# Eleven of the 128-row gathers of the expert stage cut into 120 and 8 rows, in a two-block layer stack on one core

## The chip, the core and the metric

The kernel runs on one core of one Trainium2 chip. The core has five engines that run side by side: TensorE (PE, matmuls), VectorE (DVE), ScalarE (ACT), GpSimd (POOL) and SyncE (SP). Data comes from HBM into the on-chip memory through 16 DMA engines that all queues of the core share. The metric is the device time of the whole kernel in microseconds (us). Three runs of the kernel before gave 3064.83, 3064.99 and 3065.25 us, a median of 3064.99 us.

## What is computed

The reference runs two blocks of two layers each on 256 tokens of width 1024. The first block (feed-forward, delta rule, window attention, memory attention) isn't touched by the change. Each layer of the second block ends in an expert stage, and this is where the change lies:

```python
def peer_ffn(xn, wq, subkeys, u_tab, v_tab):      # 8 heads, 16 experts for each head and token
    ...
    top_s, top_i = lax.top_k(sc, PEER_TOPK)
    ...
    best, ci = lax.top_k(cand, PEER_TOPK)
    ...
    idx = i1 * PEER_N_KEYS + i2                   # number of an expert, of 16384
    g = jax.nn.softmax(best, axis=-1)
    ...
        act = jax.nn.gelu(jnp.einsum('ckd,cd->ck', u_tab[ic], xc), approximate=False)
        return jnp.einsum('ck,ckd->cd', (gc * act).astype(v_tab.dtype), v_tab[ic])
```

Each token picks 8 x 16 = 128 experts of its own. For every one of them a row of `u_tab` and a row of `v_tab`, 1024 float32 numbers each, must be read: the dot product of the token with the first gives the weight with which the second is added to the token's output.

## The kernel before, in words

The tokens lie in two tiles (`TT = 2`) of 128, one token in each partition. The two tables are stored side by side, so that an expert is one piece of 2 x 1024 float32 = 8 KB in `table_uv`. A layer has `GATHERS` = 8 heads x 2 tiles x 16 choices = 256 gathers, numbered n = 0 to 255. Gather n belongs to head n // 32, tile n // 16 % 2 and choice k = n % 16, and it fetches 128 experts, one for each token of the tile: 1 MB. The sixteen gathers of a head and tile are a group, i = n // 16, so a layer has sixteen groups.

- GpSimd issues the gathers in order, in `gpsimd` (L3621 to L3647). Before each it waits for the use of its place to end (`v_used`, L3636), and at k = 0 for the expert numbers of the group (`idx_ready`, L3626). A gather is one indirect DMA (L3641): the numbers are read from `idx[:, h % 2, tt, k]`, one in each partition, and each partition receives its row. The last three gathers of a layer (`APART` = 253 and on) are fetched as two halves (L3644, L3646).
- There are twelve places for rows: eight in `arena` (`SLOTS`) and the four of the weight ring `ring` (`RING2`). Each place has a semaphore, `row_loaded[place]`, to which each gather adds 16. `_places` plans beforehand which gather goes where (`PLACE`), how many have been there before (`PLACE_USE`), and which gather must have been used up (`ROW_AHEAD`).
- VectorE waits in `product` (L3530) for `row_loaded` to reach 16 x `PLACE_USE` and then forms the dot product of the first half of the row with the token (L3532). Between the products it finds the best experts of the next head and writes their numbers into `idx` (`numbers`, L3432, which adds one to `idx_ready`).
- ScalarE applies the gelu (L3081), multiplies by the softmax weight (L3098) and puts the result on the diagonal of a 128x128 matrix (L3101).
- TensorE multiplies this matrix with the second half of the row and sums over all gathers in PSUM (`weighed_row`, L2823). Its end (`v_used`) frees the place. Beside it TensorE forms the queries and scores of the heads to come (L2768, L2742), and near the end of the first layer some projections of the next.
- SyncE issues the loads of weights. Its queue is written out in `sync`: a loop over the slabs of both layers. At slab `S_DQ` of the second layer it waits until the rows of the first are used (L2412, L2413), and after the loop it waits for the output (L2451) and stores it (L2453).

Two queues issue the DMAs of this stage, then: GpSimd the gathers, one after the other, and SyncE the slabs of the next layer once the places come free. An indirect DMA over 128 partitions leaves 128 packets of 8 KB and 16 semaphore words of 4 bytes in the trace.

Of the kernel before, what the change touches and what calls it, by code (L numbers as in the profile page):

```python
# [9 lines left out]
U32 = mybir.dt.uint32  # L10
# [4 lines left out]
P = 128  # L15
# [3 lines left out]
TT = T // P  # L19
DEPTH = 2  # L20
# [2022 lines left out]
GT = GROUP // P  # L2043
# [8 lines left out]
PEER_HEADS, KEYS, TOPK = 8, 128, 16  # L2052
# [21 lines left out]
RING2 = 4  # L2074
MEM2_AT, MEM2_T_AT = 10, 12
PER_HEAD = TT * TOPK
GATHERS = PEER_HEADS * PER_HEAD
SLOTS = 8
# [31 lines left out]


PLACE, PLACE_USE, ROW_AHEAD = _places()
DIAGS = 4


# [4 lines left out]
APART = GATHERS - 3  # L2120
# [47 lines left out]
def second_block(nc, stack, bank, x_tok, stream, params, mem_rows, consts, keys, ffn_rows, peer_uv, out, rows_by_dve, rows_by_pool,  # L2168
# [3 lines left out]
    with ExitStack() as ctx:  # L2172
        def sb(name, *shape, dt=F32):
            return ctx.enter_context(nc.sbuf_tensor(name, [P, *shape], dt))
# [58 lines left out]
        spad = sb("spad", GT, S_TAPS - 1 + T)  # L2233
        extra = sb("extra", 12 * P)
        more = sb("more", 24 * P)
        scv = sg.rearrange("p (a t) -> p a t", a=GT)
        subk = sq[:, :, :].rearrange("p c t -> p (c t)")

# [42 lines left out]
        def row_slot(l, n):  # L2281

            place = PLACE[l][n]
            if place < SLOTS:
                return rows[:, SLOT_AT[place]]
            return ring[:, place - SLOTS].rearrange("p b n -> p (b n)")
# [52 lines left out]
        ma_done, mt_done, mo_done = in_turn("ma_by_pe", 4, 4, 1)  # L2339
        ma_max, ma_ready = in_turn("ma_by_dve", 4, 1)  # L2340
        ma_exp, mt_copied = in_turn("ma_by_act", 8, 4)
        lam_sums = sig("lam_sums", 1)
        lam_exp = sig("lam_exp", 1)
        pool_ready = sig("pool_ready", 1)
        poolw_done, cmean_done, cvar_done, pw_done = in_turn("conv_by_pe", 1, 1, 1, 1)
        conv_ready, ccentered, cscaled = in_turn("conv_by_dve", 1, 1, GT)
        csq_ready, cstd, csilu = in_turn("conv_by_act", 1, 1, GT)
        cat_sq = sig("cat_sq", N_GROUPS)
        cat_ms = sig("cat_ms", N_GROUPS)
# [37 lines left out]
        def sync(sp):  # L2387
            def hold(l, h, *only):

                n = l * STREAM2 + HELD_SLAB + h  # L2390
                at = 0
                for i, part in enumerate(held[h]):
                    some = part.shape[1] * P
                    if not only or i in only:
                        sp.dma_start(part, in_blocks(stream[n, :, at:at + some])).then_inc(held_loaded, 16)
                    at += some

            def next_memory(l, s):
                sp.dma_start(memory_slab(s).rearrange("p b n -> p (b n)"), stream[l * STREAM2 + s]).then_inc(mem_loaded, 16)

            for n in range(RING2, DEPTH * SLABS2):
                l, u = n // SLABS2, n % SLABS2
                if l > 0 and u == S_MEMK:
                    sp.wait_ge(mt_done.sem, mt_done.at(l - 1, MA_HEADS))
                    next_memory(l, u)
                    continue
                if l > 0 and u == S_MEMV:
                    sp.wait_ge(mo_done.sem, mo_done.at(l - 1, 1))
                    next_memory(l, u)
                    continue  # L2410
                if u == S_DQ:
                    sp.wait_ge(u_used.sem, u_used.at(l - 1, GATHERS - 2))  # L2412
                    sp.wait_ge(v_used.sem, v_used.at(l - 1, MEM_ROWS_FROM))  # L2413
                if l > 0 and u == S_GATE:
                    sp.wait_ge(v_used.sem, v_used.at(l - 1, NO_RING_FROM))
                fetch(sp, n)
                if l > 0 and u == S_DK:
                    sp.wait_ge(held_done.sem, held_done.at(l - 1, PEER_HEADS - HELD_FROM))
                    sp.dma_start(cst[:, ALIBI:ALIBI + SLAB], consts[:, ALIBI:ALIBI + SLAB]).then_inc(in_loaded, 16)
                    sp.dma_start(prm[:, M_POOLW:M_COLS], params[l, :, M_POOLW:M_COLS]).then_inc(in_loaded, 16)  # L2420
                if u == S_DV:
                    hold(l, 4, 0)
                    hold(l, 2)
                if u == S_OUT:
                    sp.wait_ge(ds_biased.sem, ds_biased.at(l, 2 * DF_HEADS))
                    hold(l, 6)
                if u == S_OUT + 2:
                    sp.wait_ge(do_done.sem, do_done.at(l, 1))
                    sp.dma_start(last_out, stream[l * STREAM2 + LAST_OUT_SLAB]).then_inc(last_out_loaded, 16)
                    sp.wait_ge(ma_done.sem, ma_done.at(l, MA_HEADS))  # L2430
                    hold(l, 1)
                if u == S_OUT + 3:
                    sp.wait_ge(pool_ready.sem, pool_ready.at(l, 1))
                    sp.wait_ge(poolw_done.sem, poolw_done.at(l, 1))
                    hold(l, 4, 1)
                    hold(l, 5)
                    sp.wait_ge(do_done.sem, do_done.at(l, 1))
                    sp.wait_ge(mo_done.sem, mo_done.at(l, 1))
                    hold(l, 7)
                    sp.wait_ge(conv_ready.sem, conv_ready.at(l, 1))  # L2440
                    sp.wait_ge(short_ready.sem, short_ready.at(l, 1))
                    sp.wait_ge(cscaled.sem, cscaled.at(l, GT))
                    sp.wait_ge(pw_done.sem, pw_done.at(l, 1))
                    hold(l, 3)
                if u == S_OUT:
                    sp.wait_ge(slab_done.sem, slab_done.at(l, S_DV + 1))
                    sp.dma_start(wq0.rearrange("p b n -> p (b n)"),
                                 stream[l * STREAM2 + QUERY0_SLAB]).then_inc(wq0_loaded, 16)
            for tt in range(TT):
                for half in range(2):  # L2450
                    sp.wait_ge(x_done.sem, x_done.at(DEPTH - 1, 2 * tt + half + 1))  # L2451
                    part = slice(half * HALF, half * HALF + HALF)
                    sp.dma_start(out[tt, :, part], x_tok[:, tt, part]).then_inc(stored, 16)  # L2453
            sp.wait_ge(stored, 16 * 2 * TT)
# [729 lines left out]
        def vector(dve, step):  # L3184
# [27 lines left out]
            for l in range(DEPTH):  # L3212
# [314 lines left out]
                def product(n):  # L3527

                    tt, k = n // TOPK % TT, n % TOPK
                    dve.wait_ge(row_loaded[PLACE[l][n]], 16 * PLACE_USE[l][n])  # L3530
                    u = row_slot(l, n)[:, 0:D]
                    v.tensor_tensor_reduce(u, u, tok[:, tt, :], 1.0, 0.0, ALU.mult, ALU.add,  # L3532
                                           dots[:, tt, k:k + 1]).then_inc(u_used.sem, 1)
# [57 lines left out]
        def gpsimd(pool, step):  # L3591
# [3 lines left out]
            for l in range(DEPTH):  # L3595
# [25 lines left out]
                for n in range(GATHERS):  # L3621
                    h, tt, k = n // PER_HEAD, n // TOPK % TT, n % TOPK
                    if n == 1 or n == TOPK // 2:
                        passed(idx_ready, idx_ready.at(l, 2 if n == 1 else 3))
                    elif k == 0 and n > 0:
                        passed(idx_ready, idx_ready.at(l, h * TT + tt + 3))  # L3626
                    if ROW_AHEAD[l][n] < 0:
                        if l < DEPTH - 1 and PLACE[l][n] in MEM_PLACES:
                            passed(slab_done, slab_done.at(l + 1, MEM_PLACES.index(PLACE[l][n]) + 1))
                        elif PLACE[l][n] >= SLOTS:  # L3630
                            passed(slab_done, slab_done.at(l, S_OUT + (PLACE[l][n] - SLOTS - S_OUT) % RING2 + 1))
                        elif PLACE[l][n] in (CAT_SLOT, LAST_OUT_SLOT):
                            passed(out_done, out_done.at(l, 4))
                        elif PLACE[l][n] == QUERY0_SLOT:
                            passed(q0_done, q0_done.at(l, 3))
                    passed(v_used, v_used.at(l, ROW_AHEAD[l][n] + 1))  # L3636
                    if n == 0:
                        passed(idx_ready, idx_ready.at(l, 1))
                    number = bass.IndirectOffsetOnAxis(ap=idx[:, h % 2, tt, k:k + 1], axis=0)
                    if n < APART:  # L3640
                        g.indirect_dma_start(out=row_slot(l, n), out_offset=None, in_=peer_uv, in_offset=number  # L3641
                                             ).then_inc(row_loaded[PLACE[l][n]], 16)
                    else:
                        g.indirect_dma_start(out=row_slot(l, n)[:, 0:D], out_offset=None, in_=peer_uv, in_offset=number  # L3644
                                             ).then_inc(row_loaded[PLACE[l][n]], 16)
                        g.indirect_dma_start(out=row_slot(l, n)[:, D:2 * D], out_offset=None, in_=peer_uv, in_offset=number,  # L3646
                                             element_offset=D).then_inc(v_half_loaded[n - APART], 16)  # L3647
# [245 lines left out]
```

## Time and profile before

| | us |
|---|---|
| three runs, median (lowest to highest) | 3064.99 (3064.83 to 3065.25) |
| the profiled execution, its own time | 3063.82 |
| span of the profiled execution | 3062.0 |
| expert stage of the first layer (from the first gather's data to the last) | 1636 to 2284 |
| expert stage of the second layer | 2410 to 3056.5 |
| PE busy | 2882.4 (94%) |
| DVE busy | 2013.2 (66%) |
| ACT busy | 996.5 (33%) |
| POOL busy | 775.7 (25%) |

The page of the profile gives the busy time of each engine, the span in 40 equal slices, the DMA queues, the chain of work that ended last, and the costliest groups of instructions. The rows of the slices show two phases: up to slice 21 TensorE is busy all the time and the DMA engines about half of it; from slice 22 on the DMA engines are at 9 tenths or more in all but two slices and move 421 GB/s. Queue q0 is that of GpSimd, q1 that of SyncE, q10 that of ScalarE; q8 and q14 fetch instructions. The DMA share in the rows is the mean over the 16 DMA engines, so one engine alone is 1/16, or 0.06; overlapping packets can bring it slightly above 1.

### The profile page before, as it was taken

What the parts mean: (1) busy time and instruction counts of PE and PEld (TensorE: products, weight loads), DVE (VectorE), ACT (ScalarE), POOL (GpSimd) and SP (SyncE); (2) the same over time, 40 slices, a digit from 0 to 9 for tenths busy, and PEclk for the clock granted to TensorE, in tenths of its full rate; (3) what the DMA queues carried; (4) which work ended last, traced back from release to release, by engine and by line L of the source; (5) the groups of instructions that cost most, each with busy time, mean ns of one, the idle gap of its engine ahead of it and who ended that gap; (6) DMA issues with size and microseconds to landing.
All of it is one profiled execution on the core that took longest, in us unless ns stands there. A gap on an engine that the chain in (4) does not pass through costs nothing.

```text
span 3062.0 us, 38899 instructions
## 1 busy us (share of the span) xinstructions
PE 2882.4 (94%) x14668; PEld 1939.6 (63%) x14668; DVE 2013.2 (66%) x4446; ACT 996.5 (33%) x2628; POOL 775.7 (25%) x664
## 2 busy tenths in 40 slices
PE   8999999999999999999999988888989998888877
PEld 8957898895994899798685533333448553333322
DVE  7753664775774656477576866666656686666665
ACT  1112231110101324021264444444445454444443
POOL 0010340000001043000013544444421254444442
PEclk9999999999999999999999999999999999999999
DMA  6544324454454333455458999999995799999998
GB/s 237 179 172 136 114 103 138 176 182 165 166 186 165 131 111 111 139 202 221 148 215 328 421 421 421 422 421 422 421 384 204 295 421 421 422 421 422 421 421 360
DMA packets 119995, 831.69 MB, mean 272 GB/s; under 512 B 13440, under 2 KB 16000, under 8 KB 21376
## 3 DMA queue, kind: packets, MB, share of 16 engines
q0 software_dynamic: 74592, 536.90, 42.3%
q1 hardware_dynamic: 43632, 282.74, 26.1%
q10 hardware_dynamic: 1584, 9.56, 0.9%
q8 instruction: 116, 1.90, 0.2%
q14 instruction: 71, 0.58, 0.1%
HBM read 828.10 MB, written 1.05 MB: 271 GB/s over the span
## 4 chain that ended last, share of the span: by engine, by line
PE 68%; DMA 20%; ACT 5%; DVE 4%; issue 1%; POOL 0%; ACTq 0%; POOLq 0%; SPq 0%; DVEq 0%
DMA arena<-table_uv,idx 16%; PE bank L2823 13%; PE bank L531 12%; PE bank L591 9%; PE bank L430 6%; PE bank L518 5%; PE bank L760 4%; DMA ring<-table_uv,idx 4%; PE bank L2503 3%; PE bank L1024 3%; PE bank L2691 2%; ACT diag L3101 2%; PE bank L457 2%; DVE arena L3532 1%; PE bank L2538 1%
## 5 line engine op out<-in xcount | busy, mean ns | idle before, releaser
L2823 PE MATMUL bank<-arena,diag 128*128 128x512 f32 x1316 | 641.7, 613 | 99.5 <-ACT diag L3101 92.5
L3532 DVE CUSTOM_DVE_ANT_0 arena<-arena 128x1024 f32<-128x1024 f32 x330 | 403.3, 1225 | 231.6 <-DMA arena<-table_uv,idx 231.1
L3641 POOL DMA_INDIRECT arena<-table_uv,idx x324 | 356.8, 1101 | 580.5 <-PE bank L2823 399.0
L2823 PEld LDWEIGHTS bank<-arena,diag 128*128 128x128 f32 x1316 | 230.4, 190 | 419.9 <-ACT diag L3101 243.3
L2823 PE MATMUL bank<-ring,diag 128*128 128x512 f32 x728 | 358.0, 618 | 59.5 <-ACT diag L3101 57.3
L3081 ACT ACTIVATE dots<-dots 128x1 f32<-128x1 f32 x512 | 103.5, 202 | 639.2 <-DVE dots L3532 638.4
L3532 DVE CUSTOM_DVE_ANT_0 ring<-ring,arena 128x1024 f32<-128x1024 f32 x182 | 222.9, 1225 | 132.4 <-DMA ring<-table_uv,idx 132.3
L2823 PEld LDWEIGHTS bank<-ring,diag 128*128 128x128 f32 x728 | 129.1, 192 | 238.5 <-ACT diag L3101 140.7
L2034 POOL TENSOR_TENSOR x_tok<-arena,ktail 128x1024 f32<-128x1024 f32 (+1 forms) x10 | 22.6, 2259 | 1002.7 <-ACT arena L1053 1002.7
L3641 POOL DMA_INDIRECT ring<-table_uv,idx x182 | 204.8, 1125 | 237.8 <-PE bank L2823 224.7
L3101 ACT ACTIVATE diag<-cst,dots 128x128 f32<-128x128 f32 x504 | 202.4, 402 | 47.7 <-PE bank L2823 1.1
L518 PE MATMUL bank<-x,ring 128*128 128x128 f32 x1408 | 173.3, 277 | 9.8 <-DMA ring<-stream 9.4
L518 PEld LDWEIGHTS bank<-x,ring 128*128 128x128 f32 x1408 | 165.8, 194 | 11.4 <-issue 8.5
L430 PE MATMUL bank<-x,ring 128*128 128x256 f32 x768 | 167.1, 379 | 0.0
L430 PEld LDWEIGHTS bank<-x,ring 128*128 128x128 f32 x768 | 145.8, 190 | 21.1 <-issue 1.9
L3098 ACT ACTIVATE dots<-dots,soft 128x1 f32<-128x1 f32 x504 | 148.4, 294 | 16.2
L2503 PE MATMUL bank<-xn,ring 128*128 128x256 f32 x448 | 99.4, 380 | 0.0
L2503 PEld LDWEIGHTS bank<-xn,ring 128*128 128x128 f32 x448 | 84.8, 190 | 14.2 <-issue 3.2
L591 PE MATMUL bank<-ring,hid 128*128 128x512 f32 x184 | 86.7, 593 | 0.0
L2014 POOL TENSOR_TENSOR pad<-ring 128x512 f32<-128x512 f32 x12 | 15.2, 1268 | 251.3 <-DMA ring<-stream 197.2
L531 PE MATMUL bank<-Q,ring 128*128 128x128 f32 x528 | 70.0, 276 | 0.2
L531 PEld LDWEIGHTS bank<-Q,ring 128*128 128x128 f32 x528 | 64.3, 192 | 0.6 <-DVE X L1414 0.6
(747 smaller groups left out, 5008.8 us busy)
## 6 DMA issues: line engine op xcount, KB each, us to landing
ring<-stream SPq DMA_DIRECT2D x238, 1024.0 KB, 4.9
ktail<-ln_rows ACTq DMA_DIRECT2D x6, 1024.0 KB, 5.0
arena<-stream SPq DMA_DIRECT2D x6, 1024.0 KB, 9.4
arena<-table_uv,idx POOLq DMA_INDIRECT x336, 21.1
ring<-table_uv,idx POOLq DMA_INDIRECT x182, 20.8
arena<-mem_rows SPq DMA_DIRECT2D x2, 1024.0 KB, 10.3
more<-stream SPq DMA_DIRECT2D x2, 1024.0 KB, 8.6
cst<-stream SPq DMA_DIRECT2D x2, 1024.0 KB, 7.7
```

The costliest lines, as they stand in the source:

```text
L430: last = mm(out[:, half * T:half * T + T], w[:, half * KC + k, :], rhs[:, k, :], start=(k == 0), stop=(k == KC - 1))
L518: mm(out[:, lo:lo + P], w[:, at_k + k, :], x[:, at_k + k, 0:P], start=(k == 0), stop=(k == KC // 2 - 1))
L531: last = mm(out, weights[:, k, :], rhs[:, k, :], start=(k == 0), stop=(k == KC // 2 - 1))
L591: return mm(bank[W_ACC[i]][:, :], lhs, rhs, start=(w == 0), stop=(w == DOWN_SLABS - 1))
L760: last = mm(bank[b][:, n * P:n * P + P], weights[k], rhs[:, k, :], start=(k == 0), stop=(k == KC // 2 - 1))
L2503: last = mm(out_[:, half * T:half * T + T], w[:, half * KC + k, :], rhs[:, k, :], start=(k == 0), stop=(k == KC - 1))
L2823: last = mm(bank[4 + 2 * tt + half][:, :], diag[:, n % DIAGS, :], row_slot(l, n)[:, D + 512 * half:D + 512 * half + 512], start=(h == 0 an ...
L3081: value = fn(dots[:, tt, k:k + 1], dots[:, tt, k:k + 1], ACT.Gelu)
L3098: step.did(fn(dots[:, tt, k:k + 1], dots[:, tt, k:k + 1], ACT.Copy, scale=soft[:, h % 2, tt, k:k + 1]))
L3101: fn(diag[:, n % DIAGS, :], c_("ident"), ACT.Copy, scale=dots[:, tt, k:k + 1]).then_inc(diag_ready.sem, 1)
L3532: v.tensor_tensor_reduce(u, u, tok[:, tt, :], 1.0, 0.0, ALU.mult, ALU.add, dots[:, tt, k:k + 1]).then_inc(u_used.sem, 1)
L3641: g.indirect_dma_start(out=row_slot(l, n), out_offset=None, in_=peer_uv, in_offset=number).then_inc(row_loaded[PLACE[l][n]], 16)
```

## The change

In groups 2 to 12 of each layer the gather of choice k = 8 (n = 40, 56, ... 200) is issued as two indirect DMAs: one for partitions 0 to 119 and one for partitions 120 to 127. Both add 16 to the semaphore of the place, so `product` waits for sums that a new helper `_loaded` works out beforehand (`ROW_LOADED`, 32 for a parted gather). The second DMA reads its eight numbers from partitions 0 to 7 of a new tile `idx_last`. SyncE copies them there: `indices_of_last_tokens` issues eleven small DMAs for each layer, 8 partitions x 16 numbers (64 bytes) each, each after `idx_ready` of its group and after the copy before it has landed. GpSimd waits for the copy (`idx_moved`) between the two DMAs. For the first layer the copies stand in SyncE's queue ahead of its waits at `S_DQ`, for the second ahead of the output. One semaphore (`lam_sums`) is merged with another to make room for `idx_moved`.

```diff
+PARTED_GROUPS, PARTED_K = tuple(range(2, 13)), TOPK // 2
+PARTED = tuple(TOPK * i + PARTED_K for i in PARTED_GROUPS)
+MOST = 120
+ROW_BRINGS = [32 if n in PARTED else 16 for n in range(GATHERS)]
+def _loaded():
+
+    counts, at = [0] * (SLOTS + RING2), []
+    for l in range(DEPTH):
+        at.append([])
+        for n in range(GATHERS):
+            counts[PLACE[l][n]] += ROW_BRINGS[n]
+            at[l].append(counts[PLACE[l][n]])
+    return at
...
+        idx_last = sb("idx_last", 2, TT, TOPK, dt=U32)
...
-        lam_sums = sig("lam_sums", 1)
+        idx_moved = sig("idx_moved", 16 * len(PARTED))
...
-        conv_ready, ccentered, cscaled = in_turn("conv_by_dve", 1, 1, GT)
+        lam_sums, conv_ready, ccentered, cscaled = in_turn("conv_by_dve", 1, 1, 1, GT)
...
+            def indices_of_last_tokens(l):
+
+                for at, i in enumerate(PARTED_GROUPS):
+                    h, tt = i // TT, i % TT
+                    sp.wait_ge(idx_moved.sem, idx_moved.at(l, 16 * at))
+                    sp.wait_ge(idx_ready.sem, idx_ready.at(l, i + 3))
+                    sp.dma_start(idx_last[0:P - MOST, h % 2, tt, :], idx[MOST:P, h % 2, tt, :]).then_inc(idx_moved.sem, 16)
...
                 if u == S_DQ:
+                    indices_of_last_tokens(l - 1)
...
+            indices_of_last_tokens(DEPTH - 1)
...
-                    dve.wait_ge(row_loaded[PLACE[l][n]], 16 * PLACE_USE[l][n])
+                    dve.wait_ge(row_loaded[PLACE[l][n]], ROW_LOADED[l][n])
...
-                    if n < APART:
+                    if n in PARTED:
+                        most = bass.IndirectOffsetOnAxis(ap=idx[0:MOST, h % 2, tt, k:k + 1], axis=0)
+                        g.indirect_dma_start(out=row_slot(l, n)[0:MOST], out_offset=None, in_=peer_uv, in_offset=most
+                                             ).then_inc(row_loaded[PLACE[l][n]], 16)
+                        pool.wait_ge(idx_moved.sem, idx_moved.at(l, 16 * (PARTED.index(n) + 1)))
+                        others = bass.IndirectOffsetOnAxis(ap=idx_last[0:P - MOST, h % 2, tt, k:k + 1], axis=0)
+                        g.indirect_dma_start(out=row_slot(l, n)[MOST:P], out_offset=None, in_=peer_uv, in_offset=others
+                                             ).then_inc(row_loaded[PLACE[l][n]], 16)
+                    elif n < APART:
```

## Rows read from the trace of the kernel before

**Rows 1.** The page: queues (packets, MB, share of 16 engines), then shares of the last-ending chain.
```profile
q0 software_dynamic: 74592, 536.90, 42.3%
...
PE 68%; DMA 20%; ACT 5%; DVE 4%; issue 1%; POOL 0%; ACTq 0%; POOLq 0%; SPq 0%; DVEq 0%
```

**Rows 2.** Busy time by window, the two expert stages (window, us, engines, PEclk, DMA share, GB/s).
```profile
1636.00:2283.00 647.00, 573.88 (x1477) 254.81 (x1475) 450.55 (x1105) 291.97 (x867) 285.72 (x258) 0.99 1.01 418
2410.00:3057.00 647.00, 559.73 (x1402) 239.65 (x1400) 447.36 (x1094) 281.67 (x845) 285.04 (x258) 0.99 1.00 416
```

**Rows 3.** Waits for DMA: VectorE's products, whole span, by kind of place.
```profile
DVE arena L3532 <- DMA arena<-table_uv,idx: 231.1, 237, 2.2
DVE ring L3532 <- DMA ring<-table_uv,idx: 132.3, 136, 2.3
```

**Rows 4.** The same windows at the second stage's end, POOL alone (window, us, POOL, PEclk, DMA share, GB/s).
```profile
3040.00:3047.00 7.00, 0.00 (x0) 1.00 1.01 408
...
3047.00:3048.00 1.00, 0.00 (x0) 1.00 0.91 365
3048.00:3050.00 2.00, 0.00 (x0) 1.00 0.58 236
3050.00:3052.00 2.00, 0.00 (x0) 1.00 0.23 92
3052.00:3054.00 2.00, 0.00 (x0) 1.00 0.11 45
3054.00:3056.00 2.00, 0.00 (x0) 1.00 0.06 25
3056.00:3057.00 1.00, 0.00 (x0) 1.00 0.03 12
3057.00:3059.00 2.00, 0.00 (x0) 1.00 0.00 0
```

**Rows 5.** The chain that ended last, at the first stage's end and the second's (start, us).
```profile
2271.11 13.32 DMA arena<-table_uv,idx
...
3030.74 24.95 DMA arena<-table_uv,idx
```

**Rows 6.** DMA queues in the first stage (1636 to 2283): packets, MB, share.
```profile
q8 instruction: 12, 0.20, 0.1%
...
q14 instruction: 19, 0.16, 0.1%
```

**Rows 7.** GpSimd in order of time: the gather n = 40 of the first layer, and n = 41.
```profile
1724.75 0.93 POOL L3641 DMA_INDIRECT arena<-table_uv,idx  x1 [0.78 <-PE bank L2823]
1727.36 0.98 POOL L3641 DMA_INDIRECT arena<-table_uv,idx  x1 [1.68 <-PE bank L2823]
```

**Rows 8.** VectorE in order of time: the numbers of group 2 of the first layer.
```profile
1700.10 0.18 DVE L3432 SCALAR_TENSOR_TENSOR idx<-pick 128x16 uint32<-128x16 f32 x1
```

**Rows 9.** One line's instructions: second halves of split gathers (ns min/median/max), then gathers' landing, second stage.
```profile
L3646 POOL DMA_INDIRECT arena<-table_uv,idx x6: 942/978/1169, 2258.5 to 3032.0; - x6
...
DMA to landing us min/median/max: 6.8/25.2/27.4
```

**Rows 10.** Waits of SyncE's queue, and small or short DMAs to landing.
```profile
SPq L2453 <- DVE x_tok L3208: 642.7, 3, 642.2
SPq L2372 <- PE bank L2823: 633.4, 1, 633.4
...
memln<-mem_ln SPq DMA_DIRECT2D x1, 8.0 KB, 12.4
```

More of the change, by code:

```diff
@@ L2112 @@
 PLACE, PLACE_USE, ROW_AHEAD = _places()
+PARTED_GROUPS, PARTED_K = tuple(range(2, 13)), TOPK // 2
[10 more added lines that the diff above has]
+    return at
+ROW_LOADED = _loaded()
 DIAGS = 4
```

## The prediction

> **What bounds the kernel now.** I read the page first, then the busy time by window, then the waits, and last the end of the expert stage in windows of one and two microseconds. The page puts 20% of the last-ending chain on DMA [rows 1], and all of that lies in the two expert stages. In both stages the 16 DMA engines have a share of 1.01 and 1.00 over 647 us each, at 418 and 416 GB/s, while PE is busy for 574 and 560 us, DVE for 450 and 447, POOL for 286 and 285 [rows 2]. So neither compute engine nor GpSimd is the limit: the DMA engines are, from the first gather to the last. VectorE's waits say the same: 237 + 136 = 373 of its 512 products wait for their row, each for about 1 us [rows 3].
>
> A gather is 128 packets of 8 KB. 518 issues, 512 less the six split ones and two for each of those, times 144 packets give 74,592, which is the count of the queue [rows 1]; 144 is 128 rows and 16 semaphore words, so each of the 16 DMA engines moves 8 rows of a gather. Near 420 GB/s, 1.05 MB take 2.49 us, and **one row on one DMA engine takes 2.49 / 8 = 0.311 us**.
>
> The end of the second stage shows what else matters. Up to 3047 all engines work (share 1.01); then the share falls to 0.91, 0.58, 0.23, 0.11, 0.06, 0.03 and 0 [rows 4]. The engines don't finish together. 0.06 is one engine in 16: from 3054 on one engine works alone. In 3052 to 3054 the share 0.11 x 2 us x 16 is 3.5 us of engine time: 2.0 of the last one and 1.5 of the one before, which so ends at about 3053.5; 0.03 x 16 = 0.5 puts the end of the last at 3056.5. **The last DMA engine ends 3.0 us behind the second last.** Summed over the windows (0.91 + 1.16 + 0.46 + 0.22 + 0.12 + 0.03 = 2.90 us) the average engine ends at 3049.9, 6.6 us ahead of the last. At the end of both stages the chain stands on a gather's landing [rows 5], hence on the last engine. In the first stage the next layer's slabs hide the tail; I take the same 3.0 us. What makes one engine late the rows don't say outright; beside the gathers there are 12 + 19 fetches of instructions in the first stage, 0.1% + 0.1% of 16 engines, or 2 x 0.001 x 16 x 647 = 21 us of one engine's time [rows 6]. That is enough for 6.6 us if they are uneven.
>
> So the time of a stage is the work of its busiest DMA engine. What matters about the change is on which engines the rows of the eleven parted gathers fall.
>
> **The change part by part.**
> - Bytes: none are added. Eleven gathers in each layer, 11 x 8 = 88 rows in the second DMAs. 16 more semaphore words for each pair are of 4 bytes; one 1 MB gather carries as many now. Taken as nothing.
> - GpSimd: 22 more DMA issues, each at most as dear as the second half of a split gather, 0.98 us [rows 9], and at least nothing, in all 0 to 22 us of GpSimd. It has time: a row comes every 2.49 us, an issue takes 0.93, and before the gathers n = 40 and 41 it sat 0.78 and 1.68 us until TensorE freed a place [rows 7]. If the next gather is issued 1 us late, the engines' queues cover it, since a gather lands 25.2 us after its issue in the second stage [rows 9]: ten gathers' worth. Cost 0; without the cover it would be 22 x 1 = 22 us.
> - The new wait of GpSimd on `idx_moved`: behind it stand all later gathers, and VectorE for their rows. The numbers of group 2 are written at 1700.28 [rows 8], and n = 40 is issued at 1724.75 [rows 7], 24.5 us later. A copy of 64 bytes x 8 isn't in the trace; the nearest rows are SyncE's 8 KB load, 12.4 us to landing [rows 10], as the upper end, and nothing as the lower. I take 5 us, nearer the low end as the copy is small. All of it fits in the 24.5 us, and then 25 us of queued gathers cover again. Cost 0.
> - SyncE: it waits 633.4 us at L2372 through the first stage and 642.2 us at L2453 through the second [rows 10]. Its queue is empty then, and the copies stand ahead of these waits; groups 2 to 12 are over long before either ends. Cost 0.
> - VectorE: the same wait with another number; the merged semaphore changes no order. Cost 0.
> - What is left is **where 88 + 11 x 120 rows fall**. [...] No row of before shows a DMA of another shape than 128 partitions, so I bound it for the last engine, per layer: left out in all eleven pairs it loses 88 rows, 27.4 us; given one of the eight rows each time it gains 11 rows, 3.4 us. From above this is +3.4 us; from below it is not 27.4, since the second-last engine is next: 3.0 us, and never more than the 6.6 us of a perfect levelling.
>
> Which value? If the engine left out changes from pair to pair (each DMA beginning where the last ended), 88 extra rows over 16 engines are 5.5 each, and 11 of 16 engines are left out once: these come to 5.5 - 8 = -2.5 rows, -0.8 us; the other five to +5.5 rows, +1.7 us. For the last engine that is -0.8 with 11/16 and +1.7 with 5/16, about 0.0 on the mean for each layer; the second last, even at +1.7, still ends 1.3 us ahead of where the last ends now. Two layers: -1.6 to +3.4, likeliest near 0. I take this, as every gather so far has treated all engines alike, and expect 0.0 on 3064.99. On the profiled execution (3063.82 us, span 3062.0, 1.8 around it, 1.2 below the median) the sum is the same: no change.
>
> [...]
>
> **The rivals.**
> 1. *The engine left out is always the same, and it is the last one.* Then the last is 27.4 us ahead and the second last sets the end: 3.0 us earlier in each layer, 3064.99 - 6.0 = 3059.0. If the second last is one of the eight, it gets 3.4 us and the gain is gone (3.0 - 3.4 = -0.4). For: one engine alone is last [rows 4]. Against: 27.4 us is far more than the 3.0 to be won, and only one in 16 engines can be it. [...]
> 2. *Slower: the eight extra rows go to the same eight engines each time, and the last one is among them.* The place is the end of each stage; the price is 11 x 0.311 = 3.4 us per layer, 6.8 in all: 3071.8. It decides as soon as the last engine gets more rows than it loses; over 3.0 us of extra on the second last counts too. For: 8 of 16 engines are in it. Against: only if the order is fixed.
> 3. *The change doesn't move work at all*: 120 rows are cut in another way, or the last engine is neither left out nor in the eight. 3065.0.
> 4. *GpSimd stalls*, by a copy that lands later than 24.5 + 25 us after its numbers, or a DMA over 120 partitions that is built slowly. Each us over the cover costs a us, up to 22 times; 3075 or more.
> 5. *Every late engine is relieved by luck*: up to 6.6 us per layer, 3051.8.
>
> **How the numbers follow.** Turning start or nothing moved (main case and rival 3): 0.58, time 3065.0, its own range 3063.4 to 3068.4. Rival 1: 0.17. Rival 2: 0.17. Rival 4: 0.04. Rival 5: 0.04. A measurement of this kernel can tell about 0.2%, 6.1 us, from no change: bounds 3058.9 and 3071.1. Rival 1 ends just inside; I give a third of it (0.06) to faster, with rival 5 that is 0.10. Rival 2 ends just outside; 0.14 of it and rival 4 make 0.18 for slower. The rest, 0.72, is within. The range goes to the ends of rivals 1 and 2, 3059.0 to 3071.8; some 0.07 lies below and 0.08 above.
>
> **What would show it.** In the profile of the changed kernel: the fall of the DMA share at the end of the second stage. If the last 3 us at 0.06 are gone, the last engine was relieved; if they grow to about 6, rival 2 holds; with a turning start they stay within 2 us of 3.0. q0 should hold 22 x 16 = 352 packets more. GpSimd's waits on `idx_moved` should be below 1 us; if not, rival 4. VectorE's wait total should stay near 363 us. Wrong for certain I am if the stages' DMA share falls below 1.0 in the middle, where the parted gathers lie.

## The result, and the profile after

The changed kernel takes 3211.06 us (3206.61 to 3215.53 in four runs) against 3064.91 us of the kernel before (3063.99 to 3065.25): a ratio of 1.0478, 95% interval 1.0465 to 1.049. It is **146 us slower**, 6.6 us for each of the 22 parted gathers. The forecast was no change, with a range up to 3071.8 us.

The page of the changed kernel, its head, the slices of DMA, the busy share of the DMA queues and the last-ending chain:

```profile
span 3213.7 us, 38965 instructions
...
DMA  6543334554553333554589999999965999999998
GB/s 238 172 164 135 107 119 144 185 180 160 184 188 120 123 109 131 196 193 165 219 332 399 373 364 378 343 366 364 421 242 208 421 369 365 383 342 353 363 402 331
...
q0 software_dynamic: 75296, 536.91, 44.5%
...
PE 62%; DMA 27%; DVE 5%; ACT 5%; issue 1%; POOL 1%; ACTq 0%; SPq 0%; DVEq 0%; POOLq 0%
```

The DMA engines are as busy as before, nine tenths and more in both expert stages, but in most slices they move 340 to 380 GB/s in place of 421. The bytes of q0 are the same (536.91 MB against 536.90 in [rows 1]) and its packets took a larger share of the longer span. By stage, in windows from the first gather's data to the last, which answer to [rows 2] (window, us, busy time of PE, PEld, DVE, ACT and POOL, granted clock, DMA share, GB/s):

```profile
1636.00:2351.00 715.00, 592.74 (x1464) 263.23 (x1463) 446.77 (x1095) 289.76 (x860) 297.11 (x269) 0.94 1.00 376
2485.00:3208.00 723.00, 587.01 (x1400) 250.12 (x1399) 447.45 (x1093) 281.23 (x844) 295.77 (x269) 0.94 1.00 372
```

The share is 1.00 in both; the rate has fallen from 418 and 416 to 376 and 372 GB/s. So no DMA engine sits idle for want of work: the packets themselves take longer. The windows of 1 us around the first parted gather show where (n = 40 of the first layer; POOL alone, then clock, share, GB/s):

```profile
1737.00:1738.00 1.00, 0.47 (x1) 1.00 1.05 410
1738.00:1739.00 1.00, 0.46 (x1) 1.00 1.14 254
1739.00:1740.00 1.00, 0.00 (x0) 1.00 0.98 221
1740.00:1741.00 1.00, 0.54 (x1) 1.00 1.05 246
1741.00:1742.00 1.00, 0.40 (x1) 1.00 0.99 197
1742.00:1743.00 1.00, 0.00 (x1) 1.00 0.94 221
1743.00:1744.00 1.00, 1.00 (x1) 1.00 1.12 246
1744.00:1745.00 1.00, 0.75 (x1) 1.00 1.02 254
1745.00:1746.00 1.00, 0.00 (x0) 1.00 0.93 188
1746.00:1747.00 1.00, 0.00 (x0) 0.72 0.92 295
1747.00:1748.00 1.00, 0.22 (x1) 0.50 1.01 418
```

For nine microseconds the 16 engines together work at about half their rate. The nine windows from 1738 on moved 2,122 in place of 9 x 421 = 3,789 (GB/s times us); the difference is 4.0 us of full rate. The trace's records of single packets say the same: of the 259 packets of 8 KB that start in these nine microseconds only 11 take less than 0.34 us, and their median is 0.58 us; of the 462 in the same nine microseconds of the kernel before, all take 0.309 to 0.324 us. So nearly every packet is slow, those of the neighbouring gathers too. Over both stages, the time that the 8 KB packets take beyond 0.314 us each, divided by the 16 engines, is 134.6 us more than before, in an execution that is 151.7 us longer. This sum is called *slow packets* below.

GpSimd is no cause of it, as its instructions in order of time show (start, us, what, idle before it and by whom):

```profile
1724.77 0.98 POOL L3671 DMA_INDIRECT arena<-table_uv,idx  x1 [0.59 <-PE bank L2852]
1726.05 0.90 POOL L3675 DMA_INDIRECT arena<-table_uv,idx_last  x1 [0.30 <-DMA idx_last<-idx]
1727.36 1.01 POOL L3678 DMA_INDIRECT arena<-table_uv,idx  x1 [0.40 <-PE bank L2852]
```

The gather n = 40 is issued at 1724.77, as before [rows 7], its eight rows 1.3 us later, and n = 41 at 1727.36, to the hundredth where it was. And over the whole span, for the new tile `idx_last` (who waited: us, times):

```profile
DVE arena L3561: 53.1, 14
DVE ring L3561: 26.8, 8
POOL arena L3675: 0.3, 1
```

GpSimd waited for the copy of the numbers once, for 0.3 us, as far as the profile shows. VectorE waits for the 22 parted gathers 80 us in all, 3.6 us each, and the other waits of its products grew as well, from 231.1 and 132.3 us [rows 3] to these:

```profile
DVE arena L3561 <- DMA arena<-table_uv,idx: 280.0, 228, 4.7
DVE ring L3561 <- DMA ring<-table_uv,idx: 154.7, 127, 3.6
```

The forecast looked to the end of the second stage (POOL, clock, DMA share, GB/s):

```profile
3192.00:3194.00 2.00, 0.00 (x0) 1.00 0.69 281
3194.00:3196.00 2.00, 0.00 (x0) 1.00 0.25 102
...
3203.00:3204.00 1.00, 0.00 (x0) 1.00 0.12 49
3204.00:3205.00 1.00, 0.00 (x0) 1.00 0.06 25
3205.00:3208.00 3.00, 0.00 (x0) 1.00 0.06 26
3208.00:3209.00 1.00, 0.00 (x0) 1.00 0.01 4
```

One engine works alone for some 4 us, where it was 3.0, but the average engine now ends some 12.7 us before the last, where it was 6.6. The engines end further apart, and that is some 6 us of the second layer's loss.

### The profile page after: what moved, and what is told of

The parts are those of the page before. It is cut to its first block, busy times and chain, and to the rows that moved or that the text cites. A ratio compares the mean times of both kernels' runs of the same rounds, so it can differ in the third digit from the quotient of the medians.

```text
span 3213.7 us, 38965 instructions
## 1 busy us (share of the span) xinstructions
PE 2935.7 (91%) x14668; PEld 1959.5 (61%) x14668; DVE 2016.1 (63%) x4446; ACT 996.0 (31%) x2628; POOL 798.1 (25%) x686
## 3 DMA queue, kind: packets, MB, share of 16 engines
q0 software_dynamic: 75296, 536.91, 44.5%
## 4 chain that ended last, share of the span: by engine, by line
PE 62%; DMA 27%; DVE 5%; ACT 5%; issue 1%; POOL 1%; ACTq 0%; SPq 0%; DVEq 0%; POOLq 0%
PE bank L531 11%; DMA arena<-table_uv,idx 11%; DMA arena<-table_uv,idx_last 10%; PE bank L2852 9%; PE bank L591 8%; PE bank L430 6%; PE bank L518 4%; PE bank L760 4%; DMA ring<-table_uv,idx_last 4%; PE bank L2532 3%; PE bank L1024 3%; DMA ring<-table_uv,idx 2%; PE bank L2720 2%; PE bank L457 2%; DVE arena L3561 1%
## 5 line engine op out<-in xcount | busy, mean ns | idle before, releaser
L2852 PE MATMUL bank<-arena,diag 128*128 128x512 f32 x1316 | 679.4, 645 | 166.4 <-ACT diag L3130 160.7
L2852 PEld LDWEIGHTS bank<-arena,diag 128*128 128x128 f32 x1316 | 242.7, 199 | 505.5 <-ACT diag L3130 312.1
L3678 POOL DMA_INDIRECT arena<-table_uv,idx x310 | 338.1, 1091 | 655.2 <-PE bank L2852 480.2
L2852 PE MATMUL bank<-ring,diag 128*128 128x512 f32 x728 | 373.7, 642 | 90.8 <-ACT diag L3130 89.4
L3561 DVE CUSTOM_DVE_ANT_0 ring<-ring,arena 128x1024 f32<-128x1024 f32 x182 | 223.2, 1227 | 182.4 <-DMA ring<-table_uv,idx 154.7
L3678 POOL DMA_INDIRECT ring<-table_uv,idx x174 | 197.9, 1137 | 266.2 <-PE bank L2852 256.0
```

Source lines behind the costliest of these rows:

```text
L2852: last = mm(bank[4 + 2 * tt + half][:, :], diag[:, n % DIAGS, :], row_slot(l, n)[:, D + 512 * half:D + 512 * half + 512], start=(h == 0 an ...
```

## The experiments

The theory with which I began (A): the destinations count. A DMA whose rows go to some sets of partitions makes the packets slow while it is in flight, and one whose rows go to others doesn't. The sets that I tried and the prices that I expected come from a supposition of mine about which engine writes which partitions at the same time; no row names the engine or the partition of a packet, so the runs can show the effect and not its mechanism. Rivals were the small DMA itself (B), having two DMAs to a gather with a wait between them (C), and the number of engines that take part (D), which no row shows either. Each run is compared with runs of the kernel before on the same chip.

### One of the two DMAs alone

```diff
                     if n in PARTED:
...
-                        others = bass.IndirectOffsetOnAxis(ap=idx_last[0:P - MOST, h % 2, tt, k:k + 1], axis=0)
-                        g.indirect_dma_start(out=row_slot(l, n)[MOST:P], ...)
```

> Left out: in the eleven parted gathers of each layer the eight rows of partitions 120 to 127 are not fetched; the copies of the numbers and GpSimd's wait on them stay. [...] Theory B (the small DMA of eight rows is what holds everything up): at most 3065 us, less by the missing rows, 22 x 0.16 = 3 us. Theory C (two DMAs to a gather, or the wait on the copy, cost the time): the second issue is gone, so at most a third of the 146 us, below 3115 us.

Measured: 3200.2 us, ratio 1.0442 (1.0412 to 1.0472); for theory A I had expected 3190 to 3240 us. 135 us are there without the eight rows; with the missing 3.4 us added, **139 us, or 6.3 us for each DMA over 120 partitions**. B and C fall. The slow packets make 126.0 us of it, up to 0.9 us for a packet in the nine microseconds from 1738 on. The other way round, with the DMA over 120 partitions taken out:

```diff
-                        most = bass.IndirectOffsetOnAxis(ap=idx[0:MOST, h % 2, tt, k:k + 1], axis=0)
-                        g.indirect_dma_start(out=row_slot(l, n)[0:MOST], ...)
```

> Left out: in the eleven parted gathers of each layer the rows of partitions 0 to 119 are not fetched; only the DMA over the last eight partitions is issued. The missing rows are worth 22 x 2.33 = 51 us. [...] Theory B: as slow as the whole change but for the missing rows, 3211 - 51 = 3160 us. Theory C: 3065 - 51 = 3014 us, with nothing on top.

Measured: 3032.3 us (two executions, 3028.9 and 3035.7), ratio 0.9894 (0.9865 to 0.9923), within the 3030 to 3045 us that I had expected for theory A. 3064.8 - 51.3 = 3013.5 would be free of cost; 18.8 us are left over, 0.86 us for each DMA of eight rows. It is a small part of the price, and what it adds on top of the other, 146 - 139 = 7 us in all, lies within the intervals.

### Two DMAs over all partitions

```diff
-                        g.indirect_dma_start(out=row_slot(l, n)[0:MOST], ..., in_offset=most)
+                        g.indirect_dma_start(out=row_slot(l, n)[:, 0:D], ..., in_offset=number)
                         pool.wait_ge(idx_moved.sem, idx_moved.at(l, 16 * (PARTED.index(n) + 1)))
-                        g.indirect_dma_start(out=row_slot(l, n)[MOST:P], ..., in_offset=others)
+                        g.indirect_dma_start(out=row_slot(l, n)[:, D:2 * D], ..., in_offset=number, element_offset=D)
```

> Nothing is left out: the same eleven gathers of each layer are parted by bytes, two DMAs over all 128 partitions with half a row each, with the copies and the wait on them kept. Theories A and B: no DMA has an odd shape, so 3065 us, at most 3 us more. Theory C (two DMAs and the wait): 3150 to 3211 us.

Measured: 3066.1 us in eight runs, ratio 1.0005 (0.9994 to 1.0016). The second issue, the wait, SyncE's copies and 22 x 144 more packets (128 half rows and 16 semaphore words each) cost at most 5 us together and likely 1. These were the steps of my forecast that I had put at nothing, and they are nothing.

### Two DMAs over 64 partitions each, and still slow

```diff
-MOST = 120
+MOST = 64
```

> [...] Theory B: 3065 us.

Measured: 3204.7 us, ratio 1.0457 (1.0426 to 1.0487), 6.4 us for each pair. Nothing is left out here: both DMAs together fetch the whole gather. I had expected 3065 us for theories B and D, and 3120 to 3210 for theory A. By the packet count of q0 (74,944, or 352 more than before) each DMA leaves 64 rows and 16 semaphore words, as many words as a whole gather. So the loss isn't bound to the sizes 120 and 8. On how many engines the rows go the count doesn't tell, and by itself this run doesn't settle D. Theory A stands, but its least price of 2.5 us for a gather, a gather's 2.49 us once more for half rate, was less than half of what is paid.

### The same number of rows, on other partitions

This pair decides. Both runs fetch 64 rows in each of the eleven gathers of a layer, in one DMA; only the place of the 64 partitions differs. The DMA over partitions 0 to 119 is gone in both, and SyncE copies the numbers of the 64 partitions in question.

```diff
-                        g.indirect_dma_start(out=row_slot(l, n)[MOST:P], ...)
+                        g.indirect_dma_start(out=row_slot(l, n)[32:96], ...)      # mid64
+                        g.indirect_dma_start(out=row_slot(l, n)[0:64], ...)       # low64
```

> Left out: in the same eleven gathers of each layer only partitions 32 to 95 are fetched, in one DMA. Half of 22 gathers is missing, worth 22 x 1.24 = 27 us. [...] Theory E (any DMA over fewer than 128 partitions is slow, wherever they lie): as low64, far above 3065 us.

> Left out: as mid64, the same number of rows and bytes, but partitions 0 to 63 are the ones fetched. [...] Theory E: the same as mid64, both above 3065 us.

Measured: **partitions 32 to 95 3037.9 us**, ratio 0.9916 (0.990 to 0.9933), which is 3064.0 - 27.4 + 1.3; **partitions 0 to 63 3140.5 us**, ratio 1.0242 (1.0225 to 1.0259), which is 3064.0 - 27.4 + 103.9, or 4.7 us for each DMA. 103 us lie between two kernels that differ in nothing but which 64 partitions are written. For theory A I had expected 3038 us, at most 3045, for the one and 3095 to 3120 us for the other. Theory E falls, and so does D as far as the number of engines goes with the number of rows, which is 64 in both. The run with 0 to 63 lies 20 us above its range: I had sized it as half of the 140 us of the two DMAs over 64 partitions, and it cost 104. The windows of 40 us in the first stage, first of the run with 32 to 95, then of the run with 0 to 63 (POOL, clock, DMA share, GB/s):

```profile
1760.00:1800.00 40.00, 17.27 (x17) 1.00 1.01 420
1800.00:1840.00 40.00, 17.63 (x17) 1.00 1.01 422
1840.00:1880.00 40.00, 16.96 (x17) 1.00 1.01 421
```

```profile
1760.00:1800.00 40.00, 16.13 (x16) 0.96 1.01 384
1800.00:1840.00 40.00, 14.07 (x14) 1.00 1.02 386
1840.00:1880.00 40.00, 16.37 (x15) 0.96 1.01 385
```

The same share of 1.01 to 1.02, full rate in the one and 385 GB/s in the other. From 1760 to 1800, 2 of 2,047 packets of 8 KB take over 0.4 us in the one and 175 of 1,874 in the other; in all, slow packets make 0.6 us and 83.2 us. So the loss doesn't follow the count of partitions: it follows which ones are written, by 103 us between these two sets. That this comes from engines which get in each other's way as they write is my supposition and was not shown.

### Sixty rows, partitions 32 to 91

My forecast had turned on the engine at which a parted DMA starts, and no row of before showed it. The run asks it with a piece of the set 32 to 95, which was free of cost. Left out are the other 68 rows of the eleven gathers in each layer, worth 22 x 2.49 x 68 / 128 = 29 us.

```diff
-                        g.indirect_dma_start(out=row_slot(l, n)[0:64], ...)
+                        g.indirect_dma_start(out=row_slot(l, n)[32:92], ...)
```

> [...]

Measured: 3070.0 us, ratio 1.0018 (1.0008 to 1.0028), 34 us over the 3035.7 that the missing rows would give. If the DMA started at the same engine each time, I had expected 3035 us, or 3029; if the start turned, 3055 to 3140. The windows, one DMA in each of about 40 us, show how the loss comes and goes. First layer (of the eleven, these are windows from the first to the eleventh):

```profile
1720.00:1760.00 40.00, 20.67 (x18) 1.00 1.01 419
1760.00:1800.00 40.00, 16.88 (x16) 1.00 1.02 419
...
1840.00:1880.00 40.00, 16.21 (x17) 1.00 1.02 408
...
2120.00:2160.00 40.00, 15.90 (x16) 1.00 1.01 389
```

Second layer:

```profile
2480.00:2520.00 40.00, 24.38 (x19) 1.00 1.01 396
2520.00:2560.00 40.00, 18.09 (x16) 1.00 1.02 398
...
2680.00:2720.00 40.00, 16.90 (x15) 1.00 1.01 397
2720.00:2760.00 40.00, 18.65 (x16) 1.00 1.01 419
...
2840.00:2880.00 40.00, 16.85 (x16) 1.00 1.01 408
```

The window from 2680 to 2720 holds the loss of the fifth DMA of the layer, and the sixth comes after it, as GpSimd's issues show:

```profile
2662.36 1.50 POOL L3672 DMA_INDIRECT ring<-table_uv,idx_last  x1 [0.80 <-PE bank L2852]
2704.58 1.85 POOL L3672 DMA_INDIRECT arena<-table_uv,idx_last  x1 [0.97 <-PE bank L2852]
```

The first DMA costs nothing; the loss then grows from one to the next, goes on in the second layer, and is gone again after five more, that is after 11 + 5 = 16 DMAs, and grows anew. The rates around it are 398 and 397 GB/s before the sixteenth DMA is over, 419 behind it. Engines that drift apart over a stage wouldn't do that. A start that moves on with each DMA and is back at the first of 16 engines after sixteen of them would, and I read the period as such a start; it is my estimate from these rates, as no row names the engine on which a DMA starts.

### The price of one pair, early, in the middle and late

```diff
-PARTED_GROUPS, PARTED_K = tuple(range(2, 13)), TOPK // 2
+PARTED_GROUPS, PARTED_K = (7,), TOPK // 2         # onepair; (2,) onepair2; (12,) onepair12
```

> Nothing is left out: the changed kernel with one parted gather in each layer (group 7, n = 120) and not eleven. Theory A with a fixed price of one pair, 146 / 22 = 6.6 us: 3065 + 13 = 3078 us. Theory A where the price grows as each pair finds the engines further apart (the first pair of the changed kernel moved 221 GB/s and not 421 for some 8.3 us, a loss of 4.0 us): 3069 to 3073 us. If the left-out engine were what matters (my forecast): 3059 to 3068 us.

> Nothing is left out: one parted gather in each layer as in the run with group 7, but in group 2 (n = 40), where the engines have drifted apart least. Price fixed by the DMA's shape: 3064 + 13.6 = 3077 to 3078 us, as with group 7. Price that grows with the drift of the engines: 3064 + 2 x 4 = 3072 us or less.

> Nothing is left out: one parted gather in each layer, in group 12 (n = 200), where the engines have drifted apart most. Price fixed by the shape: 3077 to 3078 us. Price that grows with the drift: 3081 us or more.

Measured, with two parted gathers in all and nothing left out: group 2 3073.0 us (ratio 1.0026, 1.0016 to 1.0036), group 7 3077.7 (1.0045, 1.0028 to 1.0061), group 12 3080.1 (1.0049, 1.0032 to 1.0065). Against the kernel before on the same chip that is 8.2, 13.6 and 15.3 us, or **4.1, 6.8 and 7.7 us for each pair**. Group 7 by itself came out as the fixed price had it (3078), and not as the growing one (3069 to 3073); group 2 refutes a fixed price, 4 us below its 3077, and 1 us above what I had given the growing one. Group 12 lies between its two forecasts, 3078 and 3081. So the price is lower early. Whether it rises from group 7 to group 12 these runs don't tell: the intervals overlap, and the two ran on different chips. Between groups 2 and 12, on one chip, all nine executions lie below all four (3075.1 at most against 3079.3 at least). The windows of 5 us at the pair in the first stage, group 2 first, then group 12:

```profile
1735.00:1740.00 5.00, 1.87 (x2) 1.00 1.03 339
1740.00:1745.00 5.00, 2.08 (x2) 1.00 1.01 218
1745.00:1750.00 5.00, 1.86 (x2) 0.71 1.01 365
```

```profile
2135.00:2140.00 5.00, 1.87 (x2) 1.00 1.06 310
2140.00:2145.00 5.00, 1.60 (x2) 1.00 0.99 213
2145.00:2150.00 5.00, 0.41 (x1) 0.77 1.01 313
2150.00:2155.00 5.00, 0.94 (x1) 0.50 1.00 388
```

The depth is the same, about half rate, but the slow stretch lasts longer: (82 + 203 + 56) x 5 / 421 = 4.0 us lost early, (111 + 208 + 108 + 33) x 5 / 421 = 5.5 us late. I read this as drift: the later a parted gather comes, the further the engines are apart, and the longer some engine is still or already in it while others are in its neighbours.

The drift can be read from the trace. Each gather adds to its semaphore 16 times, and in the kernel before the last of these comes 1.9 and 2.6 us behind the first near n = 40 of the two layers, 4.1 and 5.3 us near n = 120, and 7.0 and 7.4 us near n = 200. In the first layer it grows in steps of 1.0 us, at about 1808, 1882, 1962, 2025, 2100 and 2176, and at each of them stands one of the 19 instruction fetches of q14 [rows 6]; that these delay one engine is likely and wasn't tested. So the reading fits, but only in part: the slow packets are 4.3 us for each pair in group 2, 5.8 in group 7 and 5.8 in group 12. They stop growing though the drift goes on. Of the rest of group 12, the second stage's end shows 1.9 us: its average engine ends that much further before the last one than in the kernel before, in group 2 it is 0.5.

## Why the prediction was wrong

- **What bounds the kernel**: right. The stages are bound by the DMA engines, and the whole loss is theirs.
- **Bytes, GpSimd, the wait, SyncE, VectorE at nothing**: right, by the run with two DMAs over all partitions (1 us, at most 5) and by GpSimd's 0.3 us of waiting. The copy that I put at 5 us held GpSimd up once, by that 0.3 us. The packets of q0 rose by 704 and not by 352; the run with 64 and 64 rows has exactly 352 more, the one with 120 rows alone as many as before with 176 rows fewer, and the one with eight rows alone 176 more than its rows and 16 words each would give. So a DMA over 120 partitions and one over 8 each bring 8 semaphore words more than I counted. It costs nothing that can be seen.
- **Where the rows fall**: the turning start that I took as likeliest fits the run over 60 rows, where the loss comes and goes with a period of 16 DMAs; no row shows the start itself. That a DMA over 120 partitions leaves one engine out and that the eight rows of the other go to eight engines, one each, as the 27.4 and 3.4 us of the forecast have it, no run shows; what the runs show in their place is 6.3 us for each DMA over 120 partitions and 0.86 us for each over eight. The start decided nothing about the sign: the whole effect that I computed from it, at most 3.4 us, is small beside the loss.
- **The step that failed** is the one behind it: "one row on one DMA engine takes 0.311 us", used for every row wherever it is written. That is the time of a row in a gather over all 128 partitions. I took from [rows 2] that all engines work at full rate and asked only how many rows each gets, never which partitions they go to. Around the parted gather a row takes nearly twice that, 0.58 us at the median, and not in the parted gather alone, so that each pair costs 4 to 8 us. The bound of this term was drawn from -27.4 to +3.4 us per layer for the last engine, and from -6.6 to +3.4 for the stage; it measured +73.
- **The bound itself**: the text says that no row of before shows a DMA of another shape than 128 partitions, and then bounds its price by rows of that very shape. An operation that the trace doesn't show at all should have had its rate as an unknown too: at half rate, 22 x 2.49 = 55 us, the range would have reached to 3120 us. Even that would have been short, as the neighbouring gathers are slowed as well.
- **The rivals**: rival 4 had the right sign (3075 or more) and the wrong place, GpSimd; rivals 1, 2 and 5 moved rows at a fixed price. The sign by which I would be wrong for certain was a DMA share of the stages "below 1.0 in the middle". The share did not fall; the rate did. The share counts a packet that crawls as busy, so the sign had to be the GB/s beside it. By the sign at the stage's end, the last engine alone for 4 us and not 3, the turning start would have stood confirmed in a kernel that lost 146 us. VectorE's waits for rows, which I said would stay near 363 us, came to 280.0 + 154.7 + 79.9 = 515.
- What of the 3.0 us between the last DMA engine and the second last could be won by another way of parting wasn't tried. The cheapest pair of 120 and 8 rows costs more than that, 4 us; pieces such as partitions 32 to 95, which cost nothing to speak of, were not tried as a cut of a whole gather.

## What to carry to other kernels

In these runs the price of a cut gather went by which partitions a piece wrote: 0.06 us for partitions 32 to 95, 4.7 us for 0 to 63. So before a transfer over 128 partitions is cut, measure the pieces on the partitions that they will write, and try one cut alone before eleven. When the rate falls while the DMA share stays at 1, as here from 418 to 376 GB/s, ask what makes the packets slow and not for a late issue. And where a trace shows an operation in one shape only, its speed in another shape is an unknown of its own, to be bounded as widely as its place.

## What the runs showed of the hardware

| gathers parted or cut (22) | us for each, beyond its rows | of it slow packets |
|---|---|---|
| 128 partitions, twice half a row | 0.06 | |
| 64 rows, partitions 32 to 95 | 0.06 | 0.03 |
| 8 rows, partitions 120 to 127 | 0.86 | 0.66 |
| 60 rows, partitions 32 to 91 | 0 for the first, 1.6 on the mean | 1.6 |
| 64 rows, partitions 0 to 63 | 4.7 | 3.8 |
| 120 rows, partitions 0 to 119 | 6.3 | 5.7 |
| 64 and 64 rows | 6.4 | 6.1 |
| 120 and 8 rows | 6.6 (4.1 to 7.7 for one alone, by its place) | 6.1 (4.3 to 5.8) |

The price is the median less that of the kernel before, plus the missing rows at 2.49 us for 128, over 22. Slow packets are from the one profiled execution of each run. I hadn't expected that nearly every packet of the 16 engines is slow for nine microseconds around a gather of 2.5, nor that 64 rows on one half of the partitions cost 4.7 us where their whole transfer takes 1.2. Beside it, TensorE's granted clock fell to 0.50 some 8 us after the rate had fallen, when its rows came late (windows 1746 to 1748 above), and is 0.94 over each stage where it was 0.99; with the DMA engines as the bound I count no time to it, though no run took it apart.
